# Reordering VectorE's queue behind the last token group of a hybrid decoder layer: unit products and copies ahead of the layer norm, the samples' scalings behind the fourth unit

## The chip, the cores and the metric

The kernel runs on the 8 cores of one Trainium2 chip, the same program on each, without communication between them. The metric is device time in microseconds (us) of the slowest core. A core has five instruction queues: TensorE (PE, matmuls; PEld its weight loads), VectorE (DVE), ScalarE (ACT), GpSimd (POOL) and SyncE (SP, which issues most DMAs). Each runs its own list in order, and they meet only at semaphores.

## What is computed

One decoder layer (8 prompts of 2048 tokens, one per core, and 128 sampled sequences of 4 tokens, 16 per core), cut to what matters here:

```python
proj = rmsnorm(h) @ w_in                    # q, f, v, og (HGRN2), ca, cg (conv)
o, s_new = hgrn2_scan(silu(q), 1 - forget, v, log(forget), s0)
o_a = rmsnorm(o) * silu(og)
u = ca * sigmoid(cg)
z = depthwise_conv31(u) + bias
z = layer_norm(z) * gain + bias             # over channels
o_b = silu(z)
h = h + concat(o_a, o_b) @ w_out
h = h + (silu(xn2 @ w_gate) * (xn2 @ w_up)) @ w_down      # xn2 = rmsnorm(h)
h = h + sigmoid(rmsnorm(h) @ w_ple_gate) * (p @ w_ple_proj)
y = rmsnorm(h)
```

The recurrent states and the last rows of the convolution are outputs too.

## The kernel before

The 2048 prompt tokens of a core go in four groups of 512 (`g` = 0 to 3), 16 tiles of 128 tokens; tile 16 holds the 64 sample tokens. For each group come the input projections, the recurrence, the convolution, the layer norm and, one group later, the output projection. Behind group 3 the feed-forward starts: `UNITS` lists its pieces, and a unit is 128 hidden rows by one stretch of columns (512 tokens for the first ones): 8 matmuls for the gate half, 8 for the up half. Then come the down projection and the per-layer embedding, tile by tile.

The order on every engine is written out by hand. Around the change it is this:

- **TensorE** (`pe`, lines 987 to 1003): the halves of units 0 and 1, `cat_turn(3, 0)` and `cat_turn(3, 1)`, unit 2, `cat_turn(3, 2)` and `cat_turn(3, 3)`, units 3 and 4, the output projection of tiles 12 to 15 (`out_proj`, L783), units 5 and 6 with the transposes of those tiles, and from unit 7 on units with the samples' work between them (`samples`). `cat_turn` (L762) transposes one finished 128-token tile of the heads' output from `ctok` into a PSUM bank `pt`. There are two such banks, so `cat_turn(3, 2)` takes the bank of `cat_turn(3, 0)` and waits for VectorE's copy out of it, `cat(3, 0)`; `cat_turn(3, 3)` waits for `cat(3, 1)`. The six banks `pg` go round: the halves of unit 3 take banks that ScalarE's gate activations of units 0 and 1 free, those of unit 4 take banks that VectorE's products of units 0 and 1 free; the output projection of tile 12 needs unit 2's activation and product gone, tile 13 unit 3's, tile 14 unit 4's. `out_proj(12)` also waits, at its fifth to eighth matmul, for `z_act(3, 0)` to `z_act(3, 3)`.
- **ScalarE** (`act`): units 0, 1, 2 (`hid<-pg`, L1079, silu of the gate half), then `ln_out(3, 0..3)` (L1080, `cat<-z`), which gives `z_act` and needs the layer norm of that 128-channel slice, then units 3 and 4, then the squares and norms of tiles 12 to 15 (`h_square`, `h_norm`) with units 5 and 6 between.
- **GpSimd** (`pool`): the layer norm of slices 2 and 3 (L535 and L538), as VectorE does slices 0 and 1 (`layer_norm` of `dve`, L1572 and L1576).
- **VectorE** (`dve`): in the loop over groups, `head_out` (L1550, writes `ctok`), for g = 3 the samples' scaled queries `qdS` (L1678), keys `nkS` (L1680) and the scaled final state `Y` (L1683, four instructions), then `layer_norm(3)`; behind the loop the products of units 0 and 1 (`unit`, L1703: `hid` times the up half in PSUM), `cat_out(3, 0)` and `cat_out(3, 1)` (L1554), unit 2, `cat_out(3, 2)` and `cat_out(3, 3)`, units 3 and 4, `residual(12..15)` (L1483).
- **SyncE** (`sync`): loads of the samples' states, of `hist` (waits for the last `cat_turn`), then `store_h(12)`, `load_h(15)` into the same buffer (`hst`), further stores, and the stores of `Y`.

`qdS` and `nkS` are read by TensorE from unit 7 on (`k_turn_S`, L820 and L824), `Y` only by its store.

Of the kernel before, what the change touches and what calls it, by code (L numbers as in the profile page):

```python
# [8 lines left out]
ALU = mybir.AluOpType  # L9
# [9 lines left out]
H4 = range(4)  # L19
# [30 lines left out]
class Count:  # L50
# [12 lines left out]
    def N(self, name, *key, n=1):  # L63

        sem = SEMAPHORE.get(name, name)
        self.now[sem] = self.now.get(sem, 0) + n
        self.value[(name,) + key] = (sem, self.now[sem])
        return self.of(sem), n
# [11 lines left out]
    def W(self, name, *key):  # L80

        if self.at is None:
            return self.of("counting"), 1
        sem, value = self.at[(name,) + key]
        return self.of(sem), value
# [26 lines left out]
def build_once(counts, places, places_t):  # L112
# [3 lines left out]
    N, Dm, W = C.N, C.D, C.W  # L116
    BASE = 16512

    def at(name, off, shape, dt):
        return nc.alloc_sbuf_tensor_at(name, shape, dt, offset=BASE + off)  # L120
# [36 lines left out]
    tS = at("tS", 82944, [128, 4, TS], F32)  # L157
    ktokS = at("ktokS", 82944, [128, 512], BF16)
    LS = at("LS", 83968, [128, 4, TS], F32)
    oS = at("oS", 83968, [128, 4, TS], F32)  # L160
    qS = at("qS", 84992, [128, 4, TS], F32)
    catS = at("catS", 84992, [128, 8, TS], BF16)
    XS = at("XS", 86016, [128, 4, TS], F32)
# [5 lines left out]
    qdS = at("qdS", 90624, [128, 4, TS], BF16)  # L169
    nkS = at("nkS", 91136, [128, 4, TS], BF16)  # L170
# [49 lines left out]
    Y = at("Y", HID + 91392, [128, 4, 128], F32)  # L220
# [14 lines left out]
    def const_at(name, shape, dt):  # L235
        size = int(np.prod(shape[1:])) * (4 if dt == F32 else 2)
        here = at(name, off[0], shape, dt)
        off[0] += (size + 31) // 32 * 32
        assert BASE + off[0] <= 229344, off[0]
        return here  # L240
# [16 lines left out]
    elm = const_at("elm", [128, NG, 4, 5], F32)  # L257
# [1189 lines left out]
    def dve(e):  # L1447
# [49 lines left out]
        def log_sums(g, h):  # L1497

            e.wait_ge(*W("lf", g, h))
            e.tensor_tensor_scan(out=L[:, h, :], data0=mask[:], data1=L[:, h, :], initial=0.0, op0=ALU.mult, op1=ALU.add).then_inc(*N("b", g, h))  # L1500
            lv = L[:, h, :].rearrange("p (c t) -> p c t", t=128)
            e.wait_ge(*W("b", g, h))
            e.tensor_copy(out=em[:, g, h, :], in_=lv[:, :, 63]).then_inc(*N("bm", g, h))
            e.wait_ge(*W("bm", g, h))
            e.tensor_tensor(out=lv, in0=lv, in1=em[:, g, h, :].unsqueeze(2).to_broadcast([128, 4, 128]), op=ALU.subtract).then_inc(*N("bc", g, h))
# [46 lines left out]
        def cat_out(g, c):  # L1552
            e.wait_ge(*W("ct_ps", 4 * g + c))
            e.tensor_scalar(out=cat[:, :, 0, 128 * c:128 * c + 128], in0=P.at(("ct", g, c))[:, 0:512].rearrange("p (h t) -> p h t", t=128),  # L1554
                            scalar1=vec[:, 32:33], scalar2=None, op0=ALU.mult, op1=ALU.bypass).then_inc(*N("cat", g, c))
# [11 lines left out]
        def layer_norm(g):  # L1567
            for c in (0, 1):
                e.wait_ge(*W("rs_ln", g))
                e.wait_ge(*W("zb", g, c))  # L1570
                e.wait_ge(*W("sqz", g, c))
                e.tensor_tensor(out=z[:, c, :], in0=z[:, c, :], in1=lnA[:], op=ALU.mult).then_inc(*N("z_rs_v", g, c))  # L1572
            for c in (0, 1):
                e.wait_ge(*W("mr", g))
                e.wait_ge(*W("z_rs_v", g, c))
                e.tensor_tensor(out=z[:, c, :], in0=z[:, c, :], in1=lnB[:], op=ALU.subtract).then_inc(*N("z_ln", g, c))  # L1576
# [25 lines left out]
        for g in range(NG):  # L1602

            log_sums(g, 0)
            log_sums(g, 1)
            conv_in(g, 0)
            qk_head(g, 0)
            conv_in(g, 1)
            log_sums(g, 2)
            conv_in(g, 2)  # L1610
            conv_in(g, 3)
            qk_head(g, 1)
            log_sums(g, 3)
            if g == 3:
                e.wait_ge(*W("inS_ps", "ca"))
                e.wait_ge(*W("cgS"))
                e.scalar_tensor_tensor(out=cstS[:], in0=zS[:], scalar=1.0, in1=per_head(B.at(("ca", "S"))[:, 0:4 * TS]), op0=ALU.add, op1=ALU.mult).then_inc(*N("cstS"))  # L1617
                C.also(("caS",), "cstS")
            i0 = 4 * g - 4
            if g:  # L1620
                residual(i0)
            qk_head(g, 2)
            if g:
                residual(i0 + 1)
            qk_head(g, 3)
            if g:
                residual(i0 + 2)
                residual(i0 + 3)
                x2_turned(i0)
            e.wait_ge(*W("edge", g, 3))  # L1630
            if g:
                e.wait_ge(*W("elm0", g))
            e.tensor_tensor(out=gm[:, g, :, :], in0=em[:, g, :, :], in1=elm[:, g, :, 0:4], op=ALU.mult).then_inc(*N("gm", g))
            for s in range(4):
                e.wait_ge(*W("in_ps", g, "v", s))
                if g:
                    e.wait_ge(*W("o_ps", g - 1, 3))
                e.tensor_copy(out=V[:, s, :], in_=B.at(("v", g, s))[:]).then_inc(*N("v", g, s))
                if g and s == 1:
                    x2_turned(i0 + 1)  # L1640
            if g == 3:
                e.wait_ge(*W("inS_ps", "v"))
                e.tensor_copy(out=VS[:TS, :], in_=B.at(("v", "S"))[:TS, :]).then_inc(*N("vS"))
                e.wait_ge(*W("cstS"))
                e.tensor_scalar(out=ufs[:, :, :, 30:34], in0=cstS[:].rearrange("p c (i t) -> p c i t", t=4), scalar1=0.5, scalar2=None, op0=ALU.mult, op1=ALU.bypass).then_inc(*N("ufs_new"))
                lv = LS[:].rearrange("p h (i t) -> p (h i) t", t=4)
                e.wait_ge(*W("lfS", 3))
                for j in range(3):
                    if j:
                        e.wait_ge(*W("bS", j - 1))  # L1650
                    e.tensor_tensor(out=lv[:, :, j + 1], in0=lv[:, :, j + 1], in1=lv[:, :, j], op=ALU.add).then_inc(*N("bS", j))

            for h in H4:
                scores_out(g, h)
            for c in range(4):
                state_step(g, c)
                if g and c in (1, 3):
                    x2_turned(4 * g - 2 + c // 2)
            if g == 0:
                x_turned(4)  # L1660
                x_turned(5)
            head_sums(g, 0)
            head_sums(g, 1)
            if g == 0:
                x_turned(6)
                x_turned(7)
            head_out(g, 0)
            head_sums(g, 2)
            head_out(g, 1)
            head_sums(g, 3)  # L1670
            variance(g)
            head_out(g, 2)
            mean_rs(g)
            head_out(g, 3)
            if g == 3:
                e.wait_ge(*W("E1S"))
                e.wait_ge(*W("qS"))
                e.tensor_tensor(out=qdS[:], in0=qS[:], in1=XS[:], op=ALU.mult).then_inc(*N("qdS"))  # L1678
                e.wait_ge(*W("E2S", 3))
                e.scalar_tensor_tensor(out=nkS[:], in0=tS[:], scalar=1.0, in1=LS[:], op0=ALU.subtract, op1=ALU.mult).then_inc(*N("nkS"))  # L1680
                for h in H4:
                    e.wait_ge(*W("Y", g, 3))
                    e.tensor_scalar(out=Y[:, h, :], in0=Y[:, h, :], scalar1=elm[:, g, h, 4:5], scalar2=None, op0=ALU.mult, op1=ALU.bypass).then_inc(*N("Yout", h))  # L1683
            layer_norm(g)
            if g < 2:
                x_turned(4 * g + 8)
                x_turned(4 * g + 9)
            if g < 3:
                for c in range(4):
                    cat_out(g, c)  # L1690
            if g < 2:
                x_turned(4 * g + 10)
                x_turned(4 * g + 11)
            if g == 1:
                x_turned(16)

        def unit(k_):
            j, col, n = UNITS[k_]
            c0, cn = COLS[col]
            e.wait_ge(*W("ff_ps1", k_))  # L1700
            e.wait_ge(*W("gs", k_))
            h_ = hid[:, 4 * j + n, c0:c0 + cn]
            e.tensor_tensor(out=h_, in0=h_, in1=B.at(("ff", k_, 1))[:, :cn], op=ALU.mult).then_inc(*N("hid", k_))  # L1703
# [37 lines left out]
        def samples(k_):  # L1741
# [55 lines left out]
            elif k_ == 27:  # L1797
                x2_turned(16)

        unit(0)  # L1800
        unit(1)
        cat_out(3, 0)
        cat_out(3, 1)
        unit(2)
        cat_out(3, 2)
        cat_out(3, 3)
        unit(3)
        unit(4)
        for s in range(4):
            residual(12 + s)  # L1810
# [138 lines left out]
```

## Time and profile before

| | |
|---|---|
| runs | 985.31, 984.59, 984.0 us; median 984.59 |
| profiled execution, span of the slowest core (core 1) | 984.1 us (all cores 976.7 to 984.1) |
| TensorE busy | 906.8 us, 92% |
| VectorE busy | 453.0 us, 46% |
| ScalarE busy | 379.1 us, 39% |
| GpSimd busy | 182.0 us, 18% |

The page has no other time for the profiled execution than its span; the median of the runs lies 0.49 us above it. Times in the rows below count from the start of the core's span. A row of a timeline gives start, duration, engine, line, operation, output and inputs, their shapes, how many instructions are merged, and in brackets how long the engine had been idle and whom it waited for.

### The profile page before, as it was taken

The numbers are of one execution on the slowest core, as the hardware profiler recorded it, in microseconds if no ns is written. First come the engines' busy times: TensorE is split into PE (matmuls) and PEld (weight loads), VectorE is DVE, ScalarE is ACT, GpSimd is POOL, SyncE is SP. The second block draws the span as 40 slices with busy tenths as digits, with TensorE's granted clock in tenths as the row PEclk, the third lists the DMA queues.
The fourth block names the chain that finished last, engine by engine and source line by source line (L and its number), as shares of the span: only waits on it lengthen the run. The fifth ranks groups of instructions, "written<-read, shape, count | busy, mean of one in ns | idle before, by whom it ended". The sixth has DMA issues, their size and how long they took to land.

```text
span 984.1 us, 16577 instructions; the slowest of 8 cores (976.7 to 984.1 us)
## 1 busy us (share of the span) xinstructions
PE 906.8 (92%) x5547; PEld 466.5 (47%) x5547; DVE 453.0 (46%) x665; ACT 379.1 (39%) x630; POOL 182.0 (18%) x302
## 2 busy tenths in 40 slices
PE   4967898899899987999899999999999999999994
PEld 2434344544455443444375464645554444444442
DVE  3083547757663676569722212212213444444444
ACT  2365575486566553513321121111123333333333
POOL 6302401230150122132120000000001122122111
PEclk9987899899999998999999999999999999999998
DMA  9995107413425776763219954050520221222111
GB/s 182 155 200 139 44 6 215 151 54 107 136 86 92 216 212 165 164 157 111 69 23 160 167 89 67 1 86 1 86 93 6 89 91 54 84 92 80 60 56 54
DMA packets 71898, 100.88 MB, mean 103 GB/s; under 512 B 4155, under 2 KB 55035, under 8 KB 71801
## 3 DMA queue, kind: packets, MB, share of 16 engines
q1 hardware_dynamic: 42377, 70.43, 23.8%
q0 software_dynamic: 29440, 29.40, 20.8%
q8 instruction: 48, 0.79, 0.3%
q14 instruction: 33, 0.27, 0.1%
HBM read 101.87 MB, written 28.18 MB: 132 GB/s over the span
## 4 chain that ended last, share of the span: by engine, by line
PE 70%; DVE 11%; issue 6%; DMA 5%; ACT 4%; POOL 1%; DVEq 0%; SPq 0%; ACTq 0%; POOLq 0%
PE pg L808 29%; PE pg L1027 16%; PE pg L667 7%; PE pg L1052 6%; PE pg L665 2%; DMA hst<-xp 2%; PE pg L783 2%; DVE L L1500 2%; DMA uds<-u 2%; PE pg L1060 1%; ACT junk L1079 1%; PE pg L699 1%; DVE ctmp L1717 1%; ACT xtok L1079 1%; DMA u<-uds 1%
## 5 line engine op out<-in xcount | busy, mean ns | idle before, releaser
L808 PE MATMUL pg<-xn2T,slot 128*128 128x512 bf16 (+1 forms) x1600 | 292.1, 344 | 0.0
L808 PEld LDWEIGHTS pg<-xn2T,slot 128*128 128x128 bf16 x1600 | 156.4, 98 | 131.1 <-issue 7.3
L1027 PE MATMUL pg<-wdn,hid 128*128 128x512 bf16 (+1 forms) x748 | 166.6, 379 | 0.0
L1703 DVE TENSOR_TENSOR hid<-hid,pg 128x512 bf16<-128x512 bf16 (+1 forms) x110 | 65.2, 594 | 207.6 <-PE pg L808 204.9
L1079 ACT ACTIVATE hid<-pg 128x512 bf16<-128x512 f32 (+1 forms) x110 | 57.3, 522 | 241.7 <-PE pg L808 241.7
L1027 PEld LDWEIGHTS pg<-wdn,hid 128*128 128x128 bf16 (+1 forms) x748 | 73.0, 99 | 84.4 <-issue 0.4
L1052 PE MATMUL pg<-wpgs,xn3T 128*128 128x512 bf16 (+1 forms) x272 | 64.3, 379 | 3.0 <-DVE xn3T L1834 3.0
L667 PE MATMUL pg<-xnT_odd,win 128*128 128x512 bf16 x256 | 59.2, 392 | 4.9 <-DVE lnB L1565 3.3
L474 POOL TENSOR_SCALAR ss<-ss 128x1 f32<-128x1 f32 (+1 forms) x68 | 14.4, 212 | 257.7 <-ACT junk L1079 203.6
L1827 DVE TENSOR_TENSOR hd<-hd,pg 128x512 f32<-128x512 f32 (+1 forms) x34 | 23.4, 687 | 83.0 <-PE pg L1027 83.0
L667 PE MATMUL pg<-xnT_even,win 128*128 128x512 bf16 x256 | 58.4, 389 | 1.5 <-DVE xnT_even L1453 1.5
L783 PE MATMUL pg<-wout,cat 128*128 128x512 bf16 x256 | 56.2, 379 | 1.1 <-DVE cstS L1617 0.8
L476 POOL TENSOR_TENSOR ss<-ss,mhalf 128x1 f32<-128x1 f32 (+1 forms) x68 | 49.6, 729 | 10.1 <-POOL ss L474 0.2
L1843 DVE TENSOR_TENSOR yb<-yb,pg 128x512 f32<-128x512 f32 (+1 forms) x34 | 23.3, 687 | 50.5 <-ACT yb L1079 50.5
L1500 DVE TENSOR_TENSOR_SCAN L<-mask,L 128x512 f32<-128x512 bf16 x16 | 19.5, 1221 | 52.7 <-ACT L L1080 52.7
L1052 PEld LDWEIGHTS pg<-wpgs,xn3T 128*128 128x128 bf16 (+1 forms) x272 | 26.6, 98 | 34.9 <-issue 3.7
L667 PEld LDWEIGHTS pg<-xnT_odd,win 128*128 128x128 bf16 x256 | 25.4, 100 | 36.9 <-issue 9.6
L614 POOL DMA_DIRECT2D ptok<-pp x16 | 9.5, 597 | 177.4 <-PE pt L1036 150.9
L1079 ACT ACTIVATE yb<-pg 128x512 f32<-128x512 f32 (+1 forms) x34 | 20.3, 596 | 54.4 <-PE pg L1052 54.4
L667 PEld LDWEIGHTS pg<-xnT_even,win 128*128 128x128 bf16 x256 | 25.4, 100 | 32.8 <-issue 4.5
L783 PEld LDWEIGHTS pg<-wout,cat 128*128 128x128 bf16 x256 | 24.9, 98 | 31.5 <-issue 2.3
L699 PE MATMUL pg<-u,diag 128*32 128x512 bf16 x512 | 33.7, 418 | 5.9 <-DMA u<-uds 5.9
(228 smaller groups left out, 1141.9 us busy)
## 6 DMA issues: line engine op xcount, KB each, us to landing
u<-uds SPq DMA_DIRECT2D x64, 135.0 KB, 4.8
hst<-xp SPq DMA_DIRECT2D x16, 512.0 KB, 6.1
h1s<-hst SPq DMA_DIRECT2D x16, 512.0 KB, 5.0
hd<-h1s SPq DMA_DIRECT2D x16, 512.0 KB, 4.1
yp<-yb SPq DMA_DIRECT2D x16, 512.0 KB, 2.9
xst<-xp SPq DMA_DIRECT2D x13, 512.0 KB, 4.8
win<-w_in POOLq DMA_DIRECT2D x5, 1024.0 KB, 24.4
slot<-wg POOLq DMA_DIRECT2D x5, 1024.0 KB, 12.7
```

The source lines that it names most:

```text
L476: e.tensor_tensor(out=ss[:r, n, i:i + 1], in0=ss[:r, n, i:i + 1], in1=mhalf[:r, 0:1], op=ALU.pow).then_inc(*N("rs%d" % n, i))
L667: ins = e.matmul(bk[:], lhsT=w[:, k, 128 * n:128 * n + 128], rhs=xnT_of(g)[:, k, :], start=(k == 0), stop=(k == 7))
L699: ins = e.matmul(bk[32 * b:32 * b + 32, :], lhsT=diag[:, c, 8 * b + m, :], rhs=u4[:, c, b, 4 * m:4 * m + 512], start=(m == 0), stop=(m == 7))
L783: ins = e.matmul(bk[:r, :], lhsT=lhs, rhs=wout[:, half, k, :], start=(k == 0), stop=(k == 7))
L808: ins = e.matmul(bk[:, :cn], lhsT=w[:, k, 128 * n:128 * n + 128], rhs=xn2T[min(col, 3)][:, k, c0 - 512 * min(col, 3):c0 - 512 * min(col, 3 ...
L1027: ins = e.matmul(bk[:r, :], lhsT=hid[:, k, tok(i)], rhs=wd[:, k, 512 * half:512 * half + 512], start=(k == 0), stop=(k == 21))
L1052: ins = e.matmul(bk[:r, :], lhsT=xn3T[:, i % 2, k, :r], rhs=wpg[:, half, k, :], start=(k == 0), stop=(k == 7))
L1079: return e.activation(out=out, in_=in_, func=func, scale=scale, **more)
L1500: e.tensor_tensor_scan(out=L[:, h, :], data0=mask[:], data1=L[:, h, :], initial=0.0, op0=ALU.mult, op1=ALU.add).then_inc(*N("b", g, h))
L1703: e.tensor_tensor(out=h_, in0=h_, in1=B.at(("ff", k_, 1))[:, :cn], op=ALU.mult).then_inc(*N("hid", k_))
L1827: e.tensor_tensor(out=hd[i % 4][:r, sl], in0=hd[i % 4][:r, sl], in1=B.at(("dn", i, half))[:r, :], op=ALU.add).then_inc(*N("h2", i, half))
L1843: e.tensor_tensor(out=yb[:r, i % 3, sl], in0=yb[:r, i % 3, sl], in1=B.at(("pp", i, half))[:r, :], op=ALU.mult).then_inc(*N("prod", i, half))
```

## The change

Only VectorE's list changes; the instructions and their operands stay. `layer_norm(3)` leaves the loop and goes behind `cat_out(3, 1)`; the six instructions for `qdS`, `nkS` and `Y` leave the loop and go, as `samples_first`, between the products of units 3 and 4.

```diff
             head_out(g, 3)
-            if g == 3:
-                e.wait_ge(*W("E1S"))
-                e.wait_ge(*W("qS"))
-                e.tensor_tensor(out=qdS[:], in0=qS[:], in1=XS[:], op=ALU.mult).then_inc(*N("qdS"))
-                e.wait_ge(*W("E2S", 3))
-                e.scalar_tensor_tensor(out=nkS[:], in0=tS[:], scalar=1.0, in1=LS[:], op0=ALU.subtract, op1=ALU.mult).then_inc(*N("nkS"))
-                for h in H4:
-                    e.wait_ge(*W("Y", g, 3))
-                    e.tensor_scalar(out=Y[:, h, :], in0=Y[:, h, :], scalar1=elm[:, g, h, 4:5], scalar2=None, op0=ALU.mult, op1=ALU.bypass).then_inc(*N("Yout", h))
-            layer_norm(g)
+            if g < 3:
+                layer_norm(g)
...
+        def samples_first():
++            e.wait_ge(*W("E1S"))
+            e.wait_ge(*W("qS"))
+            e.tensor_tensor(out=qdS[:], in0=qS[:], in1=XS[:], op=ALU.mult).then_inc(*N("qdS"))
+            e.wait_ge(*W("E2S", 3))
+            e.scalar_tensor_tensor(out=nkS[:], in0=tS[:], scalar=1.0, in1=LS[:], op0=ALU.subtract, op1=ALU.mult).then_inc(*N("nkS"))
+            for h in H4:
+                e.wait_ge(*W("Y", 3, 3))
+                e.tensor_scalar(out=Y[:, h, :], in0=Y[:, h, :], scalar1=elm[:, 3, h, 4:5], scalar2=None, op0=ALU.mult, op1=ALU.bypass).then_inc(*N("Yout", h))
...
         unit(0)
         unit(1)
         cat_out(3, 0)
         cat_out(3, 1)
+        layer_norm(3)
         unit(2)
         cat_out(3, 2)
         cat_out(3, 3)
         unit(3)
+        samples_first()
         unit(4)
```

## Rows read from the trace of the kernel before

**Rows 1.** The page's first line: span and cores.
```profile
span 984.1 us, 16577 instructions; the slowest of 8 cores (976.7 to 984.1 us)
```

**Rows 2.** Chain that ended last, core 1, in order of time: start us, us, what.
```profile
...
380.19 0.41 DVE cat L1554
...
380.84 1.01 PE pt L762 x8
...
```

**Rows 3.** Timeline of TensorE, core 1, from unit 0 to the output projection.
```profile
364.68 7.07 PE L808 MATMUL pg<-xn2T,slot 128*128 128x512 bf16 x32
371.58 0.61 PE L762 MATMUL pt<-ident_b,ctok 128*128 128x128 bf16 x8
372.03 3.62 PE L808 MATMUL pg<-xn2T,slot 128*128 128x512 bf16 x16
380.84 1.01 PE L762 MATMUL pt<-ident_b,ctok 128*128 128x128 bf16 x8 [5.19 <-DVE cat L1554]
381.64 8.59 PE L808 MATMUL pg<-xn2T,slot 128*128 128x512 bf16 x32
390.07 13.98 PE L783 MATMUL pg<-wout,cat 128*128 128x512 bf16 x64
```

**Rows 4.** The same wait on the cores where it is shortest (5) and longest (6).
```profile
379.61 1.01 PE L762 MATMUL pt<-ident_b,ctok 128*128 128x128 bf16 x8 [4.98 <-DVE cat L1554]
...
378.33 1.01 PE L762 MATMUL pt<-ident_b,ctok 128*128 128x128 bf16 x8 [5.55 <-DVE cat L1554]
```

**Rows 5.** Windows, core 1: busy us of each engine, then PEclk, DMA share, GB/s.
```profile
375.65:380.84 5.19, 0.00 (x1) 0.04 (x2) 5.19 (x12) 2.35 (x4) 0.27 (x1) 0.72 1.03 298
380.84:385.00 4.16, 4.16 (x17) 2.03 (x18) 1.60 (x4) 0.58 (x1) 0.00 (x0) 0.53 0.61 173
```

**Rows 6.** Timeline of VectorE, core 1, same stretch.
```profile
371.91 1.47 DVE L1678 TENSOR_TENSOR qdS<-qS,XS 128x256 bf16<-128x256 f32 x1
...
374.71 1.87 DVE L1683 TENSOR_SCALAR Y<-Y,elm 128x128 f32<-128x128 f32 x4
376.51 1.28 DVE L1572 TENSOR_TENSOR z<-z,lnA 128x512 f32<-128x512 f32 x2
...
378.91 1.27 DVE L1703 TENSOR_TENSOR hid<-hid,pg 128x512 bf16<-128x512 bf16 x2
380.11 0.87 DVE L1554 TENSOR_SCALAR cat<-pt,vec 128x512 bf16<-128x512 bf16 x2
...
386.96 0.69 DVE L1703 TENSOR_TENSOR hid<-hid,pg 128x512 bf16<-128x512 bf16 x1 [4.52 <-PE pg L808]
```

**Rows 7.** Timelines of ScalarE and GpSimd, core 1, same stretch.
```profile
371.47 1.09 ACT L1079 ACTIVATE hid<-pg 128x512 bf16<-128x512 f32 x2
...
378.49 2.93 ACT L1080 ACTIVATE cat<-z,vec 128x512 bf16<-128x512 f32 x4 [3.87 <-DVE z L1576]
...
374.65 1.26 POOL L538 TENSOR_TENSOR z<-z,lnB 128x512 f32<-128x512 f32 x1
```

**Rows 8.** The layer norm's tile z, VectorE's line, whole span: duration ns min/median/max.
```profile
L1572 DVE TENSOR_TENSOR z<-z,lnA x8: 677/1210/1754, 106.8 to 377.1; 128x512 f32<-128x512 f32 x8
```

**Rows 9.** Timeline of core 1: a unit product that runs beside GpSimd.
```profile
478.22 2.05 POOL L587 TENSOR_TENSOR S_in<-S_in,XS 128x512 f32<-128x512 f32 x2 [13.31 <-DVE S_in L1739]
...
478.70 0.69 DVE L1703 TENSOR_TENSOR hid<-hid,pg 128x512 bf16<-128x512 bf16 x1
```

**Rows 10.** Core 1: tile 12's store, tile 15's add, the norms behind; windows as in rows 5.
```profile
394.63 0.36 SPq L305 DMA_DIRECT2D h1s<-hst  x1
...
402.69 0.69 DVE L1483 TENSOR_TENSOR hst<-hst,pg 128x512 f32<-128x512 f32 x1 [1.24 <-DMA hst<-xp]
...
410.71 2.18 ACT L1079 ACTIVATE xtok<-hst,ss 128x1024 bf16<-128x1024 f32 x2
...
386.00:388.00 2.00, 2.00 (x11) 0.94 (x10) 0.69 (x1) 0.00 (x0) 0.00 (x0) 1.00 0.00 0
...
430.00:460.00 30.00, 29.37 (x168) 13.55 (x166) 27.25 (x31) 7.78 (x9) 6.90 (x6) 1.00 0.48 134
```

More of the change, by code:

```diff
@@ L1798, in samples @@
                 x2_turned(16)
+        def samples_first():
+            e.wait_ge(*W("E1S"))
+            e.wait_ge(*W("qS"))
[5 more added lines that the diff above has]
+                e.tensor_scalar(out=Y[:, h, :], in0=Y[:, h, :], scalar1=elm[:, 3, h, 4:5], scalar2=None, op0=ALU.mult, op1=ALU.bypass).then_inc(*N("Yout", h))
         unit(0)
```

## The prediction

> **What bounds the kernel now.** The page's first line gives the span, 984.1 us on the slowest core [rows 1]. I then read the chain of work that ended last, in order of time, around the last group. There VectorE's copy `cat` (L1554) is followed, 0.24 us after its end at 380.60, by TensorE's transposes (L762) at 380.84 [rows 2]: TensorE is released by VectorE. TensorE's timeline shows what that costs [rows 3]. Units 0 and 1 run from 364.68 to the first two `cat_turn`s at 371.58, so 32 matmuls take 6.90 us at full pace. Eight transposes take 0.45 us (371.58 to 372.03). Unit 2, 16 matmuls, starts at 372.03 and would be over 3.45 us later, at 375.48. But `cat_turn(3, 2)` starts only at 380.84, after 5.19 us idle, and the same 32 matmuls then take 8.4 us (381.64 to 390.07). The reader is to see two losses: the wait, and a slow restart. The windows say what the second is: the granted clock averages 0.72 in the idle stretch and 0.53 in the 4.16 us behind it, where TensorE is busy throughout [rows 5]. So the clock fell to the lower level, 1.2 of 2.4 GHz, after the idle time and came back during units 3 and 4. All eight cores show the wait, from 4.98 us on core 5 to 5.55 on core 6 [rows 4].
>
> Why is the copy late? VectorE is never idle there. Before the copies its list holds `qdS`, `nkS` and `Y` (371.91 to 376.51), the layer norm (to 378.91) and the products of units 0 and 1 (to 380.11) [rows 6]. Of these only the two products have anything to do with TensorE's next steps, and what they need was ready by 372.56, where ScalarE ends both gate activations (371.47 plus 1.09) [rows 7].
>
> **The change, part by part.**
>
> *The copies move up.* VectorE comes free at 371.91. The first activation is done at about 372.0, the second at 372.56. Two products take 1.27 us and two copies 0.87 [rows 6]: the copies end at about 373.9 and 374.3. With the 0.24 us from copy to transposes, TensorE may turn tiles 2 and 3 at 374.1 and 374.5; it wants to at 375.48 and 375.7. Cover is 1.4 and 1.2 us. So the wait goes, 375.48 to 380.84, worth 5.36 us. With no idle time left there I expect the clock to stay up: from the start of the transposes at 380.84 to the output projection at 390.07 it took 9.23 us, and at full pace it is 0.45 plus 6.90, or 7.35, worth 1.88 us more. The output projection should start at 375.48 + 7.35 = 382.83 instead of 390.07: **7.24 us** earlier.
>
> *What the copies may cost beside GpSimd.* They and the products now run while GpSimd does its half of the layer norm, until 374.65 + 1.26 = 375.9 [rows 7]. No row shows these copies there. From below the cost is 0: a product of the same shape took 0.69 us wholly inside a GpSimd run of two at 478.22 to 480.27 [rows 9]. From above, each of the four instructions waits once for a GpSimd instruction of 1.26 us, 5.0 us in all. I take 0, the row of the same instruction.
>
> *The layer norm moves behind the copies.* It now starts at about 374.3. Its four instructions take 0.64 us each when alone (1.28 for two) [rows 6] and up to 1.754 us in the other groups, where it ran beside GpSimd's half [rows 8]: 2.6 to 7.0 us. I take two slow and two quick, 4.8, since GpSimd is nearly done: end at 379.1, at worst 381.3. ScalarE's four silus (2.93 us for four, 0.73 each [rows 7]) follow slice by slice: the last at about 381.4; at worst slice 0 is ready at 379.6 and slice 1 at 381.3, and the four silus end at 380.3, 382.0, 382.8 and 383.5. TensorE needs them at the fifth to eighth matmul of tile 12, at 382.83 + 4 x 0.216 = 383.7 to 384.3. So even the worst end is covered, and the cost is 0.
>
> *What is queued behind the layer norm.* Unit 2's product and the copies of tiles 2 and 3 (0.69 and 0.87): at worst done at 382.9. The bank of the product is wanted at 384.56 (one half of an output tile is 13.8/8 = 1.73 us [rows 3]), the copy of tile 2 at 382.83 + 4 x 1.73 = 389.7. Covered.
>
> *The samples' six instructions move behind unit 3.* They took 4.6 us, 371.91 to 376.51, part of it beside GpSimd. Alone, `qdS` and `nkS` have half the elements of a layer norm instruction of 0.64 us, so at most that each, and `Y` took 1.87 for four: between 2 and 3.2 us, upper bound the old 4.6. Before the change VectorE was idle 4.52 us ahead of unit 3's product [rows 6]; here it has such time again. Unit 3's product comes at about 382.0 to 382.7 (its activation follows the silus), the six end at about 385 (389.4 with every bound at once), and then unit 4's product, whose bank the second half of tile 14 wants at 382.83 + 5 x 1.73 = 391.5. The first residual add of tile 12 may come a microsecond late; its bank is wanted at 393.2. The waits in front of the six have all been met by then, as the six ran at 371.91 before; the keys are read only from unit 7 on. No DMA is issued by what moves; the store of `Y` stands in SyncE's queue behind tile 15's.
>
> *Other queues.* SyncE's loads of `hist`, which wait for the last `cat_turn`, come some 5 us earlier, still behind the state loads. GpSimd's next weight load waits for the squares of tile 15 and moves along.
>
> **The sum.** 7.24 us off the profiled 984.1 gives 976.9. The median of the runs stands 0.49 above that execution, so I predict 984.59 - 7.24 = 977.35, **977.4**. The other cores lose the same wait, so none should stay behind as the new slowest. Behind the stage everything hangs on TensorE's progress or on loads released by it. Late next is what was late there already: the samples' stage, where VectorE is busy 27.25 of 30 us [rows 10].
>
> **The rivals.**
>
> *Only the idle time goes (chance 0.07).* If the low clock belongs to something else in that stretch, 5.36 us are won: 979.2. Against it: the clock falls within the idle window and is up again at the end [rows 5].
>
> *The copies meet GpSimd (0.05).* The four instructions lose some 2 to 3 us; the copy comes at 376 to 377, TensorE idles 1 to 2 us and perhaps restarts slowly: 980 to 981. For it: `qdS`, 256 columns, took 1.47 us beside GpSimd, more than the 0.64 of 512 columns alone [rows 6]. Against it: the product beside GpSimd, 0.69 [rows 9]. The Trainium skill's page SBUF — State Buffer, section Who interferes with whom, says that a VectorE instruction with two SBUF inputs waits for a GpSimd instruction that reads SBUF, and one with a single SBUF input outside the two-port modes does not. By that the layer norm is slowed where it now stands and the products, whose second input is in PSUM, are not; the trace agrees (1.754 against 0.69 us), and this rival would be worth almost nothing.
>
> *Given back later (0.04).* If the samples' stage, where VectorE is full [rows 10], were paced from a fixed time, the gain would dissolve there: 984.6, no change. Against it: its instructions wait for TensorE and ScalarE, which come earlier.
>
> *Slower (0.03): tile 15's load.* Tile 12's store, 394.63 before, moves to 387.4, and tile 15's load into the same buffer follows it; the add that needs it was already 1.24 us idle for that DMA, to 402.69 [rows 10]. If store and load now run into the tail of the states' and `hist` loads, tile 15's norm comes late. That norm is the second of a pair at 410.71 (2.18 us), so the slack is under 411.8 - 402.7 = 9.1 us, less the adds, square and root between; each microsecond of lateness beyond it costs one. To end slower the load must be late by the slack plus 7.24: between 7.24 and 16.3 us, plus 2 for a loss that shows; at 9 us beyond the slack the time is 986.4. Against it: the DMA engines stood at a share of 0.00 from 386 to 388 [rows 10], where the store will fall.
>
> **How the numbers follow.** The forecast has 0.81. Its own range: the wait differs by some 0.5 us between cores [rows 4], the slow restart by a microsecond more (it depends on when the clock comes back), and the runs spread by 0.7 to each side: 976.0 to 978.6. The range to hold 8 in 10 takes in the idle-only rival: **976.0 to 979.5**. A measurement of this kernel can tell about 0.2%, 2 us, from no change. Faster by more is the forecast and the first two rivals, 0.93; the same 0.04; slower 0.03.
>
> **What would show it.** Right: TensorE's `cat_turn(3, 2)` without idle time behind unit 2, the 32 matmuls behind it in about 6.9 us at granted clock 1.00, the output projection 18.0 - 7.2 = 10.8 us after unit 2's start; VectorE's order products, copies, layer norm (some instructions over 1.2 us), with six short sample instructions between two products. Wrong: an idle row ahead of L762 or within L783, a clock under 0.9 in units 3 and 4, or later rows (the samples' stage, unit 7 on) that take longer than before by what was won.

## The result and the profile after

The changed kernel takes 0.9929 of the time of the one before, with a 95% interval of 0.9911 to 0.9947. The single times are 980.6 (the profiled execution), 976.88, 976.79 and 975.95 us, their median 976.84. Two more executions, 1079.2 and 1073.81 us, in which a die ran at a lower clock, would make it 978.74; such executions are left out here and below, of times, ratios and means. Timed once more, beside some of the experiments, it took 976.82 us, a ratio of 0.9919 (0.9905 to 0.9933).

The page's first line, to be held beside [rows 1]:

```profile
span 979.0 us, 16577 instructions; the slowest of 8 cores (969.2 to 979.0 us)
```

TensorE's timeline, core 3 (now the slowest), the same stretch as [rows 3]:

```profile
365.38 7.07 PE L808 MATMUL pg<-xn2T,slot 128*128 128x512 bf16 x32
372.28 0.61 PE L762 MATMUL pt<-ident_b,ctok 128*128 128x128 bf16 x8
372.73 3.62 PE L808 MATMUL pg<-xn2T,slot 128*128 128x512 bf16 x16
376.18 0.61 PE L762 MATMUL pt<-ident_b,ctok 128*128 128x128 bf16 x8
376.63 7.07 PE L808 MATMUL pg<-xn2T,slot 128*128 128x512 bf16 x32
383.54 13.98 PE L783 MATMUL pg<-wout,cat 128*128 128x512 bf16 x64
```

No row has idle time ahead of it. `cat_turn(3, 2)` starts at 376.18, right behind unit 2 (372.73 plus 3.45), and units 3 and 4 take the 7.07 us of units 0 and 1. The output projection starts 10.81 us after unit 2, where it was 18.04 us. The wait is gone on all eight cores.

The windows of the same core, columns as in [rows 5]:

```profile
372.28:376.18 3.90, 3.90 (x25) 2.01 (x24) 3.72 (x8) 1.62 (x3) 3.61 (x4) 1.00 1.13 279
376.18:379.50 3.32, 3.32 (x23) 1.78 (x22) 3.32 (x6) 1.51 (x3) 0.56 (x1) 1.00 0.87 223
379.50:383.54 4.04, 4.04 (x21) 1.80 (x20) 2.42 (x8) 2.50 (x5) 0.00 (x0) 1.00 1.04 295
```

TensorE is busy for the whole of each stretch and the granted clock stays at 1.00, against 0.72 and 0.53 [rows 5].

VectorE's timeline, core 3, beside [rows 6]:

```profile
372.92 1.28 DVE L1695 TENSOR_TENSOR hid<-hid,pg 128x512 bf16<-128x512 bf16 x2 [0.18 <-ACT hid L1079]
374.12 0.87 DVE L1554 TENSOR_SCALAR cat<-pt,vec 128x512 bf16<-128x512 bf16 x2
374.91 2.39 DVE L1572 TENSOR_TENSOR z<-z,lnA 128x512 f32<-128x512 f32 x2
377.22 1.28 DVE L1576 TENSOR_TENSOR z<-z,lnB 128x512 f32<-128x512 f32 x2
...
382.11 0.42 DVE L1795 TENSOR_TENSOR qdS<-qS,XS 128x256 bf16<-128x256 f32 x1
382.44 0.42 DVE L1797 SCALAR_TENSOR_TENSOR nkS<-tS,LS 128x256 bf16<-128x256 f32 x1
382.78 0.87 DVE L1800 TENSOR_SCALAR Y<-Y,elm 128x128 f32<-128x128 f32 x4
```

The order is products, copies, layer norm, samples. The copies end at 374.99, 1.19 us before TensorE wants them. Now hold this against GpSimd and ScalarE in the same stretch:

```profile
372.58 1.26 POOL L538 TENSOR_TENSOR z<-z,lnB 128x512 f32<-128x512 f32 x1
373.81 1.27 POOL L535 TENSOR_TENSOR z<-z,lnA 128x512 f32<-128x512 f32 x1
375.22 1.53 POOL L538 TENSOR_TENSOR z<-z,lnB 128x512 f32<-128x512 f32 x1
...
377.99 2.93 ACT L1080 ACTIVATE cat<-z,vec 128x512 bf16<-128x512 f32 x4 [2.68 <-DVE z L1576]
```

The products and copies lie wholly beside GpSimd's layer norm and take what they took alone (1.28 and 0.87 for two). Of the four layer norm instructions behind them one is slow, and it is the one that overlaps GpSimd: the pair at 374.91 takes 2.39 instead of 1.28. The last silu ends at 380.9; TensorE needs it at the eighth matmul of the output projection, some 4.1 us later (383.54 plus 7 x 0.216).

**Where a part of it went again.** Cut TensorE's timelines of all cores at four points: the start of unit 0, of the output projection, of the samples' first product (L824), and of tile 16's output projection. For the slowest core before (1) and after (3) this gives, in us:

| | unit 0 starts | to the output projection | to L824 | to tile 16's projection | to the end | span |
|---|---|---|---|---|---|---|
| before, core 1 | 364.68 | 25.39 | 24.34 | 77.37 | 492.32 | 984.1 |
| after, core 3 | 365.38 | 18.16 | 24.42 | 78.75 | 492.29 | 979.0 |
| difference | +0.70 | -7.23 | +0.08 | +1.38 | -0.03 | -5.1 |

The stage of the change gives 7.23 us, as forecast. The samples' stage, which starts 24 us further on, takes 1.38 us more. As a mean of the eight cores: 25.87 to 18.35, and 77.54 to 78.64. Before, two cores were above 77.4 there (78.14 and 77.96); after, seven are, at 78.70 to 79.17. Two cores also wait for the load of `hist`, core 1 for 0.71 us and core 0 for 1.33, nearly all that core 0 loses. On the other five of the seven, and for the rest of core 1's loss, it is in one place. TensorE's timeline there, core 1 before:

```profile
472.69 0.59 PE L865 MATMUL pg<-vm,ktokS 64*128 64x512 bf16 x2 [3.45 <-DVE vm L1731]
473.21 5.31 PE L808 MATMUL pg<-xn2T,slot 128*128 128x512 bf16 x16
```

and core 3 after:

```profile
466.24 1.01 PE L865 MATMUL pg<-vm,ktokS 64*128 64x512 bf16 x2 [3.36 <-DVE vm L1723]
467.19 6.30 PE L808 MATMUL pg<-xn2T,slot 128*128 128x512 bf16 x16
```

Both wait 3.4 us for VectorE's masked values `vm` of the last head; but behind it 16 matmuls, 3.62 us at full pace, take 5.31 before and 6.30 after. The windows over the last work before TensorE's restart, and from there to the next product with `vm`; first before, core 1:

```profile
468.60:472.69 4.09, 0.64 (x19) 0.54 (x18) 4.09 (x5) 0.00 (x0) 0.00 (x0) 1.00 0.27 76
472.69:478.45 5.76, 5.76 (x18) 2.07 (x18) 5.45 (x9) 0.90 (x2) 0.23 (x1) 0.70 0.00 0
```

then after, core 3:

```profile
462.10:466.24 4.14, 0.78 (x18) 0.59 (x18) 4.14 (x5) 0.00 (x0) 0.00 (x0) 0.95 0.28 79
466.24:473.42 7.18, 7.18 (x19) 2.33 (x19) 5.68 (x9) 1.01 (x2) 1.65 (x2) 0.56 0.00 0
```

Before, the clock averaged 1.00 until TensorE restarted and 0.70 over the 5.76 us behind it. After, it began to fall within the idle stretch (0.95) and averaged 0.56 behind it, and the same piece of TensorE's list took 7.18 us. The 1.42 us between account for all that core 3 loses in this stage.

### The profile page after: what moved, and what is told of

It is laid out like the page before. It is cut to its first block, busy times and chain, and to the rows that moved or that the text cites. A ratio compares the mean times of both kernels' runs of the same rounds, so it can differ in the third digit from the quotient of the medians.

```text
span 979.0 us, 16577 instructions; the slowest of 8 cores (969.2 to 979.0 us)
## 1 busy us (share of the span) xinstructions
PE 907.8 (93%) x5547; PEld 466.6 (48%) x5547; DVE 450.4 (46%) x665; ACT 379.1 (39%) x630; POOL 182.1 (19%) x302
## 4 chain that ended last, share of the span: by engine, by line
PE 73%; DVE 9%; issue 5%; DMA 5%; ACT 5%; POOL 1%; SPq 0%; DVEq 0%; ACTq 0%; POOLq 0%
PE pg L808 31%; PE pg L1027 17%; PE pg L667 7%; PE pg L1052 6%; PE pg L665 2%; DMA hst<-xp 2%; PE pg L783 2%; DVE L L1500 2%; DMA uds<-u 2%; PE pg L699 1%; PE pg L1060 1%; ACT junk L1079 1%; ACT xtok L1079 1%; DMA u<-uds 1%; DVE x2st L1453 1%
```

## The experiments

The single time is that of the slowest core, and unit 0 starts anywhere from 353.7 to 365.4 us on the cores of one kernel or another, so two kernels a microsecond apart are hard to tell by it. Each run is therefore read in three ways: its ratio, the stages (means of eight cores of the profiled execution, by TensorE's timelines), and the mean span of all cores over all executions. The experiments in a table:

| kernel | median us | ratio (95%) | wait at `cat_turn(3, 2)` | unit 0 to output projection | samples' stage | mean span, executions |
|---|---|---|---|---|---|---|
| before | 984.9, 984.2 | 1 | 4.98 to 5.55 | 25.87 | 77.54 | 979.74 (14), 979.34 (15) |
| e1_samples_only | 982.14 | 0.9966 (0.9953, 0.9979) | 3.90 to 4.15 | 24.20 | 77.50 | 976.63 (10) |
| e2_ln_only | 980.6 | 0.9945 (0.9927, 0.9962) | 2.90 to 3.15 | 23.17 | 77.46 | 975.44 (6) |
| e3_masks_early | 974.01 | 0.9886 (0.986, 0.9911) | none | 18.42 | 77.47 | 970.30 (3) |
| e4_delay4 | 977.04 | 0.9912 (0.9893, 0.993) | 0.97 to 1.20 | 19.90 | 77.91 | 972.61 (6) |
| changed_again | 976.82 | 0.9919 (0.9905, 0.9933) | none | 18.48 | 78.38 | 971.95 (4) |
| e5_samples_before_ln | 975.57 | 0.9917 (0.9898, 0.9935) | none | 18.28 | 78.30 | 971.80 (5) |
| e6_masks_on_act | 973.68 | 0.9889 (0.9873, 0.9904) | none | 18.54 | 75.18 | 968.53 (4) |
| e7_delay8 | 982.8 | 0.998 (0.9968, 0.9992) | 3.33 to 3.57 | 23.79 | 77.45 | 976.41 (11) |

The kernel before ran in both groups: 984.9 us beside e1 to e4, 984.2 beside the other four.

**Each half of the change alone.** The first moves the samples only; against the changed kernel:

```diff
-            if g < 3:
-                layer_norm(g)
+            layer_norm(g)
...
             cat_out(3, 1)
-        layer_norm(3)
```

> Only the samples' six instructions move behind unit 3; the layer norm stays ahead of the products and copies. Theory (the copies are late because VectorE's list holds two blocks ahead of them, and each block costs its own length less the cover of about 1.1 to 1.4 us): the layer norm runs beside GpSimd's half, 4.7 to 5.8 us as in groups 0 to 2, TensorE waits 3.1 to 4.2 us behind unit 2 instead of 5.2, and from the start of unit 0 to the output projection it takes 18.2 plus that plus 0 to 2 us of slow clock, 21.3 to 24.4 us (25.4 before, 18.2 after). Time 980.5 to 983.5 us. Rival (the samples' block alone is the cause, the layer norm would be covered): no wait, 18.2 us, time about 977.

The second moves the layer norm only; against the kernel before:

```diff
-            layer_norm(g)
+            if g < 3:
+                layer_norm(g)
...
         cat_out(3, 1)
+        layer_norm(3)
```

> Only the layer norm moves behind the first two copies; the samples' six instructions stay ahead of the products. Theory: these take 4.6 us, partly beside GpSimd, the first copy ends some 4.5 us later than after the change, TensorE waits 2.8 to 3.4 us behind unit 2, unit 0 to output projection 21 to 23.5 us, time 980.3 to 982.7 us. Rival (the layer norm alone is the cause): no wait, 18.2 us, time about 977.

In the stage, moving the samples alone wins 1.7 us (25.87 to 24.20), moving the layer norm alone 2.7 (to 23.17), and the two together 7.4 to 7.5: each half leaves a wait of about 3 us or more, mostly with a slow restart behind it, and only both together take these away. The times don't show this: their ratios (0.9966, 0.9945, 0.9929 and 0.9919) put the three at 3.3, 5.4 and 7.0 to 8.0 us, with the spread from ahead of unit 0 in them. On single cores both kernels overshoot the stage that was expected a little, 24.66 for 24.4 and 23.78 for 23.5. Why taking the samples' 4.6 us away saves less than that, VectorE's timeline of the first shows (core 4, its slowest):

```profile
367.17 3.42 DVE L1572 TENSOR_TENSOR z<-z,lnA 128x512 f32<-128x512 f32 x2
370.52 2.34 DVE L1576 TENSOR_TENSOR z<-z,lnB 128x512 f32<-128x512 f32 x2
372.79 1.27 DVE L1694 TENSOR_TENSOR hid<-hid,pg 128x512 bf16<-128x512 bf16 x2
373.98 0.86 DVE L1554 TENSOR_SCALAR cat<-pt,vec 128x512 bf16<-128x512 bf16 x2
```

The layer norm that now starts earlier meets GpSimd's half and takes 5.6 us (367.17 to 372.79) instead of 2.4 (376.51 to 378.91 in [rows 6]). A wait of 3.90 to 4.15 us is left, and a slow restart on every core: 8.78 to 9.20 us from the transposes to the output projection instead of 7.35. The second kernel's timelines of TensorE differ between cores; core 2, then core 1:

```profile
371.50 0.81 PE L762 MATMUL pt<-ident_b,ctok 128*128 128x128 bf16 x8 [3.15 <-DVE cat L1554]
372.17 8.71 PE L808 MATMUL pg<-xn2T,slot 128*128 128x512 bf16 x32
...
376.83 0.78 PE L762 MATMUL pt<-ident_b,ctok 128*128 128x128 bf16 x8 [3.13 <-DVE cat L1554]
377.45 7.07 PE L808 MATMUL pg<-xn2T,slot 128*128 128x512 bf16 x32
```

After the same wait, 3.15 and 3.13 us, the 32 matmuls take 8.71 us on one core and 7.07 on the other. Cores 0 and 1 took 7.52 us from the transposes to the output projection, the other six 9.20 to 9.22, 1.7 more. The wait and the slow restart are thus two things, as the forecast had them, and only the first can be counted on.

**Lateness alone.** In the changed kernel, four and then eight reductions whose result nothing reads stand ahead of the copies:

```diff
         unit(1)
+        e.wait_ge(*W("mr", 3))
+        for i_ in range(4):
+            e.tensor_reduce(out=ABS[:, 0, 4*i_:4*i_+4], in_=lnB..., op=ALU.add)
         cat_out(3, 0)
```

> The changed kernel with four extra reductions of 128x512 (0.69 us each by the rows of the heads' sums, 2.75 us together, results unused) on VectorE ahead of the first copy. Theory (cover of 1.1 to 1.4 us): TensorE waits 1.4 to 1.7 us behind unit 2, and after so short a wait the clock stays up: unit 0 to output projection 19.6 to 19.9 us, time about 1.5 above the changed kernel, 978.5 to 979.5. Rival A (a slow restart comes with any wait): 20.5 to 21.8 us, time 980 to 981. Rival B (no cover): wait 2.75 us, 20.9 us.

> The changed kernel with eight extra reductions on VectorE ahead of the first copy; four of them delayed the copy by 2.4 us and cost a wait of 1.0 to 1.2 us without a slow restart. Theory (the lateness of the copy alone makes wait and slow clock): 4.8 us later, wait 3.4 to 3.7 us, and behind so long a wait a slow restart of 1.3 to 1.9 us on most cores as with waits of 3.1 and 4.0: unit 0 to output projection 23 to 24.2 us, time 5 to 6 us above the changed kernel. Rival (the slow restart in the kernel before came from something else in that stretch, such as the layer norm or the loads): wait the same, the 8 transposes and 32 matmuls behind it in 7.4 to 7.6 us, 21.5 to 22.4 us, 3.5 to 4 us above.

Four take 2.46 us, eight 4.83. The first on core 1, the second on core 2, its slowest; TensorE's timeline of each:

```profile
369.53 0.78 PE L762 MATMUL pt<-ident_b,ctok 128*128 128x128 bf16 x8 [1.18 <-DVE cat L1554]
370.14 7.07 PE L808 MATMUL pg<-xn2T,slot 128*128 128x512 bf16 x32
```

```profile
374.42 0.88 PE L762 MATMUL pt<-ident_b,ctok 128*128 128x128 bf16 x8 [3.56 <-DVE cat L1554]
375.09 1.91 PE L808 MATMUL pg<-xn2T,slot 128*128 128x512 bf16 x4
377.23 6.55 PE L808 MATMUL pg<-xn2T,slot 128*128 128x512 bf16 x27 [0.22 <-issue]
```

2.46 us of delay make 1.18 us of wait: the cover is 2.46 - 1.18 = 1.3 us, where the prediction had 1.4 and 1.2. The clock stays up on all eight cores. With 4.83 us the wait is 3.56 (cover 1.27), seven of eight cores restart slowly, and the kernel is 6.0 us slower than the changed one (982.8 against 976.82). So no part of the change has to be undone to bring most of the loss back (23.79 us in the stage, of 25.87): the lateness of the copies is enough. For the four, the 1.4 us that was expected can be seen in the stage (19.90 against 18.48) but not in the time: 977.04 is below the 978.5 to 979.5 that were expected and within the spread of the changed kernel.

**Whether the samples had to go so far back.** They stand directly behind the copies, ahead of the layer norm:

```diff
         cat_out(3, 1)
+        samples_first()
         layer_norm(3)
...
         unit(3)
-        samples_first()
```

> The changed kernel with the samples' six instructions directly behind the first two copies, ahead of the layer norm, instead of behind unit 3. Theory (only what stands ahead of the copies counts; behind them the layer norm has 3.8 us to spare before the fifth matmul of the output projection): unit 0 to output projection 18.1 to 18.7 us, no wait inside the output projection, time as the changed kernel within 1 us. Rival (the samples had to leave the way of the layer norm, whose silus gate the output projection): TensorE waits 1 to 3 us inside the output projection, time 1 to 4 us above the changed kernel.

The ratio is that of the changed kernel, 0.9917 against 0.9919, and so are the stage (18.28 and 18.48 us) and the mean span; the median, 975.57, is 1.25 us lower, where 1 us at most was expected. What counts is what stands ahead of the copies; the order behind them is free.

**What was given back.** The changed kernel was run again (`changed_again`) with two theories of its samples' stage: 77.4 us on some cores and 78.7 to 78.8 on others, as the moment at which the clock falls inside the wait has it; or 78.7 or more on nearly all. Six cores have 78.63 to 78.71 us, two 77.38 and 77.75; by the lengths alone that is between the two, and the clock of each core decides it below.

One kernel makes the masked values of heads 1 to 3 earlier on VectorE, directly behind the states of the head before:

```diff
-            if k_ in (7, 11, 15, 19):
-                states_S((k_ - 7) // 4)
+            if k_ == 7:
+                states_S(0)
...
                 states_out((k_ - 8) // 4, (2, 3))
+                if k_ < 21:
+                    states_S((k_ - 8) // 4 + 1)
```

> The changed kernel, with VectorE's masked values of head h+1 (vm, 2.3 us) made right behind the state updates of head h, two units earlier. It asks where 1.3 of the 7.2 us won at the output projection went on most cores: from the samples' first transposes to the output projection of tile 16 it took 77.4 us before and 78.7 to 79.2 after. Theory (TensorE's clock falls at the wait for vm of the last head, 3.4 us, and whether its slow restart costs 0 or 1.4 us depends on the moment): with the wait gone the stage takes 73 to 76 us and the time falls to 972 to 975. Rival (VectorE is full there, the wait goes to the banks that its products free): the stage stays at 77 to 79 us, time 976 to 979.

Core 3, its slowest; TensorE's timeline, then the window that [rows 10] shows for the kernel before:

```profile
461.12 0.59 PE L865 MATMUL pg<-vm,ktokS 64*128 64x512 bf16 x2 [1.50 <-DVE hid L1695]
462.89 4.98 PE L808 MATMUL pg<-xn2T,slot 128*128 128x512 bf16 x16 [1.18 <-DVE hid L1695]
...
469.45 0.28 PE L880 MATMUL pg<-zbS,ones_b 128*128 128x64 bf16 x4 [0.95 <-DVE S_in L1731]
```

```profile
430.00:460.00 30.00, 29.07 (x164) 13.22 (x162) 29.62 (x30) 7.78 (x9) 11.16 (x7) 1.00 0.38 104
```

The one wait of 3.4 us is broken up, and the stage is back at 77.47 on the mean, six cores at 77.37 or 77.38. It doesn't get shorter than that, though the theory had 73 to 76: TensorE now waits for products and states of the same VectorE, which is busy 29.62 of 30 us (the window is fixed in time and lies some 10 us further into the stage here). The time, 974.01 us from three executions, lies in the theory's range of 972 to 975 and not in the rival's, but the stage, and where the waits went, are the rival's.

The other kernel takes the masks of heads 1 to 3 off VectorE, and ScalarE makes them as 16 scaled copies each (the signal `vmA` is new):

```diff
+            elif k_ in (10, 14, 18):                    # act
+                h = (k_ - 6) // 4
+                e.wait_ge(*W("vS"))
+                e.wait_ge(*W("Sn_ps", h - 1, 3))
+                for i in range(NSEQ):
+                    ins = a(vm[:TS, i, :], VS[:TS, 128*h:128*h+128], AF.Copy, seqmask[:, i:i+1])
+                ins.then_inc(*N("vmA", h))
...
-            e.wait_ge(*W("vm", h))                      # pe
+            e.wait_ge(*W("vmA" if h else "vm", h))
...
-            if k_ in (7, 11, 15, 19):                   # dve
-                states_S((k_ - 7) // 4)
+            if k_ == 7:
+                states_S(0)
```

> The changed kernel with the masked values vm of heads 1 to 3 made on ScalarE (16 copies of 64x128 each, about 0.28 us apiece, 4.5 us a head, at units 10, 14 and 18) instead of VectorE (2.3 us a head). With the masks only moved up on VectorE the stage took 77.4 us on nearly every core, with the waits at other places, so VectorE's own list seems to set it. Theory (VectorE's work between unit 12 and unit 20 paces the stage): 4.5 us less of it, stage 72 to 75 us, time 3 to 6 us below the changed kernel. Rival (another engine takes over as the pace, ScalarE's gates late behind the copies, or the banks): stage 76.5 to 79 us, time within 1.5 us of the changed kernel.

Core 6, its slowest: TensorE's timeline, the window, and ScalarE's timeline.

```profile
461.46 0.59 PE L865 MATMUL pg<-vm,ktokS 64*128 64x512 bf16 x2 [0.80 <-DVE hid L1702]
463.03 0.28 PE L880 MATMUL pg<-zbS,ones_b 128*128 128x64 bf16 x4 [0.99 <-DVE S_in L1738]
```

```profile
430.00:460.00 30.00, 30.00 (x170) 13.81 (x169) 29.06 (x33) 16.76 (x41) 7.42 (x6) 1.00 0.39 113
```

```profile
431.31 4.77 ACT L1079 ACTIVATE vm<-VS,seqmask 64x128 bf16<-64x128 bf16 x16
```

VectorE's timeline of the kernel before, core 1, for the same work:

```profile
433.11 2.27 DVE L1731 TENSOR_TENSOR vm<-VS,seqmask 64x2048 bf16<-64x2048 bf16 x1
```

ScalarE, busy 7.78 of these 30 us before [rows 10], takes 4.77 us for what VectorE did in 2.27, and no row shows TensorE waiting for it. TensorE is busy 30.00 of 30, and the stage takes 75.18 us on the mean (75.05 on five cores), 3.2 less than in the changed kernel beside it. The rival's 76.5 to 79 falls; the theory's 72 to 75 is just missed, and TensorE's waits for VectorE, which is busy 29.06 of the 30 us, are down to the two shown, 0.80 and 0.99 us. Two cores lose 0.93 and 0.37 us again some 40 us behind the stage, where TensorE waits for a load of weights (`slot`). With 973.68 us and 0.9889 this kernel beats both the one before and the changed one: its mean span is 3.4 us under the changed kernel's and 10.8 under the one before's, in the same group of runs. By the ratios it and the kernel with earlier masks (0.9886) can't be told apart; by the stage it is 2.3 us shorter.

## Why the prediction was right, and where it missed

*The wait and its cause.* As forecast: VectorE's copies were late because of what stood ahead of them. The stage alone shows it (25.39 to 18.16 us), and the delays bring most of the loss back without any of the moved work.

*The slow restart.* As forecast, 7.35 us from the transposes to the output projection (376.18 to 383.54), at granted clock 1.00. The rival that only the idle time goes falls.

*The copies beside GpSimd.* The 0 that was taken stands, and the rival with it falls: 1.28 and 0.87 us, wholly beside GpSimd. By the Trainium skill's page SBUF — State Buffer, section Who interferes with whom, a VectorE instruction with two SBUF inputs contends with a GpSimd instruction that reads SBUF, and one with at most one, outside the two-port modes, does not. These rows agree: beside GpSimd the layer norm is slowed, 2.39 for 1.28 in the changed kernel and 3.42 and 2.34 in the first experiment, and the products and copies, which read PSUM, are not.

*Layer norm and samples.* Sized too high, without effect: 3.6 us (374.91 to 378.50) where 4.8 were taken, since one instruction was slow and not two, and 1.5 us for the six samples' instructions (382.11 to 383.65) where 2 to 3.2 stood.

*Slower by tile 15's load.* The add of tile 15 that waits for this DMA, VectorE's timeline on core 3:

```profile
396.41 0.69 DVE L1483 TENSOR_TENSOR hst<-hst,pg 128x512 f32<-128x512 f32 x1 [1.49 <-DMA hst<-xp]
397.69 0.69 DVE L1483 TENSOR_TENSOR hst<-hst,pg 128x512 f32<-128x512 f32 x1 [0.59 <-PE pg L783]
```

It is 0.45 us later than the usual 1.04 and made up by the next add. From the output projection to L824 every core takes 24.33 to 24.43 us, before and after, so this rival falls too.

*What missed.* The step "Behind the stage everything hangs on TensorE's progress or on loads released by it" counted on every microsecond arriving at the end. Some 1.1 us of the 7.5 (mean of the cores; 1.38 of 7.23 on the slowest) went in the samples' stage: about 0.9 by the clock behind the wait for `vm` (the piece up to the next product with `vm` took 5.86 us before and 6.74 after, means of the cores), and about 0.2 by the wait for `hist` on two cores. In the repeat no core waits as much as 0.2 us for `hist`, and the stage is still 0.8 us longer than before. It is not the rival "given back later", which had a fixed time that swallows the gain: counted from unit 0, the stage begins 7 us earlier and ends 6 us earlier. The prediction named the place as late next, but priced it as unchanged.

*The clock behind the wait for `vm`.* TensorE's idle time there is 3.36 to 3.46 us on all 64 cores of the eight kernels that make the masks in the old place, so its length explains nothing. What differs is when the clock falls to its lower level, 1.2 GHz. Core 4 of the changed kernel, one of the two whose restart is not slower than before, shows a window of the last 2 us ahead of TensorE's restart and one from there to the next product with `vm`:

```profile
456.52:458.52 2.00, 0.00 (x0) 0.03 (x1) 2.00 (x2) 0.00 (x0) 0.00 (x0) 1.00 0.00 0
458.52:464.24 5.72, 5.72 (x18) 1.96 (x19) 5.41 (x9) 0.95 (x2) 0.18 (x1) 0.70 0.00 0
```

On 40 of the 64 cores it is so: the clock is at 1.00 until TensorE restarts, and the piece takes 5.72 to 5.77 us. On the other 24 the clock has fallen by then, as on core 3 (its mean over the same 2 us is 0.51 to 0.91), and the piece takes 6.43 to 7.21 us. No core is an exception, so the theory that the moment of the fall decides was the right one. These 24 are one core of eight in the kernel before, one of 24 in the kernels e1, e2 and e7, four of eight in e4, and 18 of 24 in the changed kernel, its repeat and e5.

*Where luck helped.* The time, 976.84 us for a forecast of 977.35, is nearer than the forecast's parts. The stage gave 7.5 us on the mean, the samples' stage took 1.1 back, and the mean span of all cores fell by 7.4 (979.34 to 971.95), some 1 us more than the two stages account for. In the profiled executions the other stretches are equal within 0.1 us, and unit 0's start differs by 2 us (mean 360.81 before, 358.79 after), though nothing was changed ahead of it. So the loss that the forecast left out was, as far as the profiles show, made up by a spread that it did not have either.

*What stays open.* Why the clock falls earlier against an equal wait in the changed kernel. The kernels fall in an order: those in which TensorE stood still at the copies for 2.9 us or more have the early fall on 2 of 32 cores, the one with about 1.1 us on four of eight, those without a stop there on 18 of 24. So a stop at the copies and a milder restart at the masks go together, some 90 us apart (376.18 and 466.24 on core 3). That one causes the other was not shown.

## What to carry to other kernels

Ahead of a copy that frees a bank or feeds TensorE, put on that engine only what TensorE needs as soon; work out the cover (here 1.3 us) and move all that exceeds it behind the copy, in whatever order. Count on the idle time as the gain, on the slow restart behind it only for waits that are long (here all cores at 3.9 us and over, none at 1.2), and look at the next long wait downstream, which may restart worse than before (1.4 us here, by when the clock fell). Judge a reordering by the length of its stage on all cores, since the slowest core's time also holds a spread from upstream that is as large as the effect of an edit.

## What the runs showed of the hardware

After waits of nearly the same length the clock fell on some cores and not on others: with 2.90 to 3.15 us on six of eight, with 3.33 to 3.57 us on seven of eight, with 0.97 to 1.20 us on none, with 3.90 us and over on all sixteen. Where it fell, eight transposes and 32 matmuls took 8.6 to 10.2 us, where not, 7.5.

Behind an idle time of 3.36 to 3.46 us, the same on 64 cores, a piece of 18 matmuls took 5.72 to 5.77 us where the clock fell only when TensorE was running again (40 cores), and 6.43 to 7.21 us where it had fallen before (24 cores).

ScalarE's 16 scaled copies of 64x128 bf16 took 4.77 us, 0.30 each, against one VectorE instruction of 2.27 us for all; twice the time on an engine with room was worth 3.2 us of the samples' stage.
